# Attention pair of a two-layer decoder step: TensorE's order changed, key pages multiplied later, the last sample's values loaded into the key buffer

### Which function is being tuned?

```python
def sb_attend(q, k, v, bias, q_pos, k_pos):
    z = einsum('bqhd,bkhd->bhqk', q, k) * scale + bias
    mask = k_pos < q_pos
    log_not = where(mask, log_sigmoid(-z), 0.0)
    after = cumsum(log_not, reverse=True) - log_not
    a = where(mask, exp(log_sigmoid(z) + after), 0.0)
    return einsum('bhqk,bkhd->bqhd', a, v)

q, k, v = qkv_project(h, w_qkv, q_gain, k_gain)      # RMS norm of q and k by head; 16 heads of 64
op = sb_prompt(q, k, v, bias)                        # 512 prompt tokens against themselves
past_k = cache_k[page_table]                         # 4 pages of 128 keys for each of 8 samples
past_v = cache_v[page_table]
os_ = sb_attend(qs, [past_k, ks], [past_v, vs], bias, q_pos, k_pos)
x += [op, os_] @ w_o
```

### What was edited?

On TensorE the v transposes (`v_turned`) move from the end of the pair before to between the scores of units 2, 3 and unit 4; unit 4's two halves get a PSUM bank each, without the wait between them (`z_half`). All four k chunks run ahead of the first `turned`, `sample_values` goes into the middle of them, `k_sums` goes ahead of `turned(3)`, and `k_turned` ahead of chunk 7. VectorE and ScalarE lists follow: the v slab is split after the weights, and `v_evac` opens the pair. GpSimd multiplies the key pages of sample b only after the weights of pair b-1 (`a_ok`); VectorE sums them in that pair. The value pages of the last sample are loaded into the key buffer `kc`, and samples 6 and 7 are finished within the last pair. The weights `aw` get two buffers; `ls` and `sps` move into unused columns of `w_raw`. The diff, cut to its core (what is left out: renumbered semaphores, the two buffers of `aw`, declarations):

```diff
-        USES = 2 * UNITS + 2
-        OS, OUT = 2 * UNITS, 2 * UNITS + 1
+        TURNED = UNITS + 1
+        OS = TURNED + UNITS
+        OUT = OS + 1
+        USES = OUT + 1
...
-            return bank(b + 2, OS)[:, 0:KD]
+            return bank(min(b + 2, NP - 1), OS)[:, 0:KD]
...
+            for hp in range(2):
+                for c in range(2):
+                    kv(hp, c)
...
+            def next_keys(b):
+                sp.wait_ge(kq_ok, PG * b)
+                q_spread(b)
+                for g in range(PG):
+                    sp.wait_ge(zs_ok, 5 * (b - 1) + g + 1)
+                    k_page(b, g)
             for hp in range(NP):
+                if hp + 2 < NP:
+                    kv(hp + 2, 0)
+                elif hp + 2 == NP:
+                    load_slab(sp, n0 + 3 * NP, 0, slab_src(io["attn_w_o"][0], 0), KD)
                 if hp >= 2:
                     sp.wait_ge(sv_mm, hp - 1)
                     for g in range(PG):
                         v_page(hp - 1, g)
-                for c in range(2):
-                    if hp + 2 < NP:
-                        kv(hp + 2, c)
-                    elif hp + 2 == NP:
-                        load_slab(sp, n0 + 3 * NP + c, c, slab_src(io["attn_w_o"][0], c), KD)
-                if hp + 1 < NP:
+                if hp + 2 < NP:
+                    kv(hp + 2, 1)
+                elif hp + 2 == NP:
+                    load_slab(sp, n0 + 3 * NP + 1, 1, slab_src(io["attn_w_o"][0], 1), KD)
+                if hp == 0:
+                    next_keys(1)
+                if hp + 2 < NS:
+                    next_keys(hp + 2)
+                elif hp + 2 == NS:
                     for g in range(PG):
-                        sp.wait_ge(zs_ok, 9 * hp + g + 1)
-                        k_page(hp + 1, g)
-                    sp.wait_ge(kq_ok, PG * hp + PG)
-                    q_spread(hp + 1)
-            sp.wait_ge(sv_mm, NS - 1)
-            for g in range(PG):
-                v_page(NS - 1, g)
+                        sp.wait_ge(zs_ok, 5 * (NS - 1) + g + 1)
+                        page_of(io["cache_v"], kc, k_cache_in, NS - 1, g)
...
+            def scores_last(hp):
+                for hd in range(2):
+                    bank_free(hp, 4 + hd)
+                for hd in range(2):
+                    r = slice(hd * HD, hd * HD + HD)
+                    pe.matmul(bank(hp, 4 + hd)[:, 0:2 * P], q_all[r, hp, P:2 * P], k_f[r, 0:2 * P], start=True, stop=False)
+                for hd in range(2):
+                    ins = pe.matmul(bank(hp, 4 + hd)[:, P:2 * P], ident_b[:, :], before_b[:, :], start=False, stop=True)
+                ins.then_inc(z_mm, 1)
...
+                v = vc if b < NS - 1 else kc
                 for g in range(PG):
-                    pe.wait_ge(v_cache_in[g], 16 * b + 16)
+                    if b < NS - 1:
+                        pe.wait_ge(v_cache_in[g], 16 * b + 16)
+                    else:
+                        pe.wait_ge(k_cache_in[g], 16 * NS + 16)
                 for c in range(2):
                     for g in range(PG):
...
-            v_turned(0)
             pe.wait_ge(const_ok, 10)
-            for hp in range(NP):
-                more = hp + 1 < NP
+            for hp in range(NP - 1):
                 scores(hp, (0, 1))
                 scores(hp, (2, 3))
+                v_turned(hp)
+                scores_last(hp)
+                chunk(hp, 0)
+                chunk(hp, 1)
                 if hp >= 2:
                     pe.wait_ge(vt_ok, 2 * hp + 2)
-                    if not more:
-                        pe.wait_ge(kt_ok, 2 * hp + 2)
-                        pe.wait_ge(zs_ok, 9 * hp)
                     sample_values(hp - 2)
-                scores(hp, (4,))
-                chunk(hp, 0)
-                chunk(hp, 1)
+                chunk(hp, 2)
+                chunk(hp, 3)
                 turned(hp, 0)
                 turned(hp, 1)
-                chunk(hp, 2)
-                chunk(hp, 3)
                 turned(hp, 2)
+                k_sums(hp + 1)
                 turned(hp, 3)
                 chunk(hp, 4)
-                if more:
-                    k_sums(hp + 1)
                 turned(hp, 4)
                 chunk(hp, 5)
                 if hp >= 2:
...
                 chunk(hp, 6)
                 output_b(hp)
                 sample_sums(hp)
+                k_turned(hp + 1)
                 chunk(hp, 7)
-                if more:
-                    k_turned(hp + 1)
-                    v_turned(hp + 1)
-            pe.wait_ge(zs_ok, 9 * NS)
-            for b in (NS - 2, NS - 1):
-                sample_values(b)
-                pe.wait_ge(o_lo_ok, NP)
-                sample_output(b)
+            hp = NP - 1
+            scores(hp, (0, 1))
+            scores(hp, (2, 3))
+            v_turned(hp)
+            scores_last(hp)
+            chunk(hp, 0)
+            chunk(hp, 1)
+            pe.wait_ge(vt_ok, 2 * hp + 2)
+            sample_values(hp - 2)
+            chunk(hp, 2)
+            chunk(hp, 3)
+            turned(hp, 0)
+            turned(hp, 1)
+            pe.wait_ge(sv_ok, 2 * hp - 2)
+            sample_sums(hp)
+            turned(hp, 2)
+            turned(hp, 3)
+            chunk(hp, 4)
+            turned(hp, 4)
+            pe.wait_ge(zw_ok, 4 * NS)
+            sample_values(hp - 1)
+            sample_output(hp - 2)
+            output_a(hp)
+            chunk(hp, 5)
+            chunk(hp, 6)
+            output_b(hp)
+            sample_output(hp - 1)
+            sample_values(hp)
+            chunk(hp, 7)
+            sample_output(hp)
...
             k_squares(0)
+            split_hi(act, n0 + NP + 2, (n0 + NP) // 2 + 1, 0)
             k_factor(0)
+            act.preload_act_table_set(SIGMOIDS)
             q_copied()
             k_tokens(0)
-            split_hi(act, n0 + NP + 2, (n0 + NP) // 2 + 1, 0)
-            v_tokens(0)
-            split_hi(act, n0 + NP + 3, (n0 + NP) // 2 + 1, 1)
-            act.preload_act_table_set(SIGMOIDS)
-            for hp in range(NP):
-                more = hp + 1 < NP
-                for u in range(UNITS):
-                    sigmoids(hp, u)
+            def next_v(hp):
+                split_hi(act, n0 + NP + 2 * hp + 3, (n0 + NP) // 2 + hp + 1, 1)
+            def pair_out(hp):
+                act.wait_ge(o_mm, hp + 1)
+                act.activation(o_hi[:, ds(hp, 1), 0:TP].rearrange("p a t -> p (a t)"), bank(hp, OUT),
+                               ACT.Copy).then_inc(o_hi_ok, 1)
+            for hp in range(NP - 1):
+                sigmoids(hp, 0)
+                sigmoids(hp, 1)
+                v_tokens(hp)
+                sigmoids(hp, 2)
+                sigmoids(hp, 3)
+                sigmoids(hp, 4)
+                next_v(hp)
+                k_squares(hp + 1)
                 turned(hp, 0)
+                split_hi(act, n0 + NP + 2 * hp + 4, (n0 + NP) // 2 + hp + 2, 0)
                 turned(hp, 1)
-                if more:
-                    k_squares(hp + 1)
-                    split_hi(act, n0 + NP + 2 * hp + 4, (n0 + NP) // 2 + hp + 2, 0)
                 turned(hp, 2)
+                act.preload_act_table_set(LOG_EXP)
+                k_factor(hp + 1)
                 turned(hp, 3)
+                if hp:
+                    sample_exp(hp - 1)
+                sample_softplus(hp)
+                act.preload_act_table_set(SIGMOIDS)
                 turned(hp, 4)
                 if hp >= 2:
                     sample_hi(hp - 2)
-                act.preload_act_table_set(LOG_EXP)
-                if hp:
-                    sample_exp(hp - 1)
-                if more:
-                    k_factor(hp + 1)
-                sample_softplus(hp)
-                if more:
-                    act.preload_act_table_set(SIGMOIDS)
-                act.wait_ge(o_mm, hp + 1)
-                act.activation(o_hi[:, ds(hp, 1), 0:TP].rearrange("p a t -> p (a t)"), bank(hp, OUT),
-                               ACT.Copy).then_inc(o_hi_ok, 1)
-                if more:
-                    split_hi(act, n0 + NP + 2 * hp + 5, (n0 + NP) // 2 + hp + 2, 1)
-                    k_tokens(hp + 1)
-                    v_tokens(hp + 1)
-            sample_exp(NS - 1)
-            sample_hi(NS - 2)
-            sample_hi(NS - 1)
+                pair_out(hp)
+                k_tokens(hp + 1)
+            hp = NP - 1
+            sigmoids(hp, 0)
+            sigmoids(hp, 1)
+            v_tokens(hp)
+            sigmoids(hp, 2)
+            sigmoids(hp, 3)
+            sigmoids(hp, 4)
+            next_v(hp)
+            act.preload_act_table_set(LOG_EXP)
+            sample_softplus(hp)
+            sample_exp(hp - 1)
+            for u in range(4):
+                turned(hp, u)
+            sample_exp(hp)
+            turned(hp, 4)
+            sample_hi(hp - 2)
+            sample_hi(hp - 1)
+            pair_out(hp)
+            sample_hi(hp)
...
+            def next_k(hp):
```

(134 more changed lines are left out.)

12 lines of the change are left out of this document (4 added, 8 removed).

### What does the profiler show before the change?

The page is one execution under the profiler, slowest core; times in us unless marked ns, Lnnn a source line. Parts: engine busy times, 40 slices in busy tenths (PEclk is TensorE's granted clock), DMA queues, the critical chain, the costliest instruction groups (busy, mean ns, idle before and its releaser), DMA issues.

```text
span 2346.8 us, 43539 instructions
## 1 busy us (share of the span) xinstructions
PE 2224.6 (95%) x18009; PEld 2117.6 (90%) x18009; DVE 1088.3 (46%) x1241; ACT 753.1 (32%) x1011; POOL 212.7 (9%) x129
## 2 busy tenths in 40 slices
PE   7999999978887999999999999999799899999998
PEld 7999999956665999999999999999675799999998
DVE  5444433367775344443345444433633544444344
ACT  4222222455554332222234222222211532222223
POOL 2000000032341200000101000000400100000100
PEclk9999999989999999999999999999899999999999
DMA  3333332444654233333222333333443233333322
GB/s 111 91 94 92 96 97 76 135 127 156 197 186 144 83 91 94 94 93 99 86 76 87 95 92 89 103 86 88 112 116 94 66 91 89 89 89 101 98 70 82
DMA packets 380347, 237.98 MB, mean 101 GB/s; under 512 B 10091, under 2 KB 363851, under 8 KB 380265
## 3 DMA queue, kind: packets, MB, share of 16 engines
q1 hardware_dynamic: 371560, 232.56, 33.8%
q10 hardware_dynamic: 8704, 4.26, 0.6%
HBM read 220.36 MB, written 7.53 MB: 97 GB/s over the span
## 4 chain that ended last, share of the span: by engine, by line
PE 64%; SPq 3%; DVE 2%; ACT 2%; issue 1%; DMA 1%; ACTq 0%; DVEq 0%
PE ps L242 59%; SPq L1407 2%; PE ps L1458 2%; PE ps L1793 1%; DVE w_lo L231 1%; DVE sg_m L1254 0%; ACT sg_m L1112 0%; ACT sg_p L1116 0%; PE ps L924 0%; SPq L1419 0%; DMA g<-g_pad 0%; PE ps L1504 0%; ACT w_hi L227 0%; DVE zs L1268 0%; DMA vc<-in_cache_v 0%
## 5 line engine op out<-in xcount | busy, mean ns | idle before, releaser
L242 PE MATMUL ps<-h_hi,w_hi 128*128 128x260 f32 x3712 | 759.3, 286 | 4.6 <-DVE h_lo L259 4.6
L242 PE MATMUL ps<-h_hi,w_lo 128*128 128x260 f32 x3712 | 751.8, 284 | 0.0
L242 PE MATMUL ps<-h_lo,w_hi 128*128 128x260 f32 x3712 | 750.5, 284 | 0.0
L227 ACT ACTIVATE w_hi<-w_raw 128x1024 fp32r<-128x1024 f32 (+1 forms) x314 | 353.5, 1126 | 1158.2 <-PE ps L242 1106.7
L242 PEld LDWEIGHTS ps<-h_hi,w_hi 128*128 128x128 f32 x3712 | 577.6, 190 | 8.4 <-issue 3.9
L242 PEld LDWEIGHTS ps<-h_hi,w_lo 128*128 128x128 f32 x3712 | 576.3, 190 | 0.0
L242 PEld LDWEIGHTS ps<-h_lo,w_hi 128*128 128x128 f32 x3712 | 574.8, 189 | 0.0
L231 DVE TENSOR_TENSOR w_lo<-w_raw,w_hi 128x1024 fp32r<-128x1024 f32 (+1 forms) x316 | 431.0, 1364 | 278.1 <-ACT w_hi L227 277.7
L242 PE MATMUL ps<-a_hi,w_hi 128*128 128x260 f32 x1408 | 283.7, 283 | 0.0
L242 PE MATMUL ps<-a_hi,w_lo 128*128 128x260 f32 x1408 | 283.1, 282 | 0.0
L242 PE MATMUL ps<-a_lo,w_hi 128*128 128x260 f32 x1408 | 282.5, 282 | 0.0
(11 more groups left out here) (207 smaller groups left out, 1631.0 us busy)
## 6 DMA issues: line engine op xcount, KB each, us to landing
w_raw<-in_ffn_wg SPq DMA_DIRECT2D x88, 512.0 KB, 3.8
w_raw<-in_ffn_wu SPq DMA_DIRECT2D x88, 512.0 KB, 3.8
w_raw<-in_ffn_wd SPq DMA_DIRECT2D x64, 704.0 KB, 4.4
kc<-in_cache_k SPq DMA_DIRECT2D x32, 512.0 KB, 4.5
vc<-in_cache_v SPq DMA_DIRECT2D x32, 512.0 KB, 5.4
w_raw<-in_attn_w_qkv SPq DMA_DIRECT2D x24, 512.0 KB, 6.7
g<-g_pad SPq DMA_DIRECT2D x128, 67.0 KB, 2.1
w_raw<-in_ple_w_gate SPq DMA_DIRECT2D x16, 512.0 KB, 3.7
```

What stands on the lines that cost most here:

```text
L227: act.activation(w_hi[:, j, 0:cols], w_raw[:, j, 0:cols], ACT.Copy).then_inc(slab_hi, 1)
L242: ins = pe.matmul(out[:, b_, :], a[:, j, w], b[:, k0 + k, b_ * HALF:(b_ + 1) * HALF], start=(first and k == kts[0] and n == 0), stop=(last ...
```

### How long did it take before?

| | before |
|---|---|
| time, median of 3 runs | 2349.74 us |
| the profiled execution's own time | 2348.76 us |
| its span | 2346.8 us |
| mean granted clock of TensorE | 0.981 |
| TensorE busy over the span | 2224.6 us (95%) |
| VectorE / ScalarE / GpSimd busy | 1088.3 / 753.1 / 212.7 us |
| TensorE busy, 652.8 to 686.8 us (one pair) | 28.38 of 34.00 us |
| TensorE busy, 748.2 to 769.3 us (after the last pair) | 10.83 of 21.10 us |

### Did it help?

The edit saved 1.2% of the run time.

The changed kernel took 2325.36 us (median of 4 runs, 2319.69 to 2327.04) beside 2351.84 us of the kernel before (4 runs). The ratio is 0.9883, with a 95% interval of 0.9861 to 0.9905: about 26 us, or 1.2%, faster. The profiled execution took 2326.73 us, with a span of 2324.8 us (before 2346.8 us) at the same mean granted clock, 0.981.

A forecast was written before the change was run, and what follows sets the result against it. The prediction took TensorE to bound the kernel, with gaps in attention. Seven pairs (21 us), the end after the last pair (9 us) and startup (4 us) sum to 34 us: 2349.7 - 34 = 2316 us, range 2300 to 2336 us.

The forecast's parts named there:

- Middle pairs, 3 us each: TensorE's gaps in a middle pair, 5.6 us: 3 us expected to go in each of seven pairs, 21 us.
- The running products undisturbed at 1.7 us: VectorE's first two running products in a pair: 6.06 us beside GpSimd's key page multiplies, 1.7 us expected without them.
- The key norm's wait should shrink: TensorE's wait for the squares ahead of the key norms, 11.4 us, expected to shrink as the k product is finished sooner.
- The key transposes wait for the page weights, 0.5 us a pair: A new TensorE wait: `k_turned` waits for the page weights, perhaps 0.5 us a pair.
- The first pair, 3 us as a pair and 4 us of startup: First pair: 3 us as one of seven pairs, and perhaps 4 us from less startup ahead of the first running products.
- After the last pair, 9 us: After the last pair: the 6.82 us transfer wait and idle around it go, work stays inside the pair; 9 us gained.
- The strongest way to the other side: VectorE's k slab split, normed key and evacuation each wait out a 2.8 us multiply: about 2375 us if unhidden; slower 0.07.

### Why was the prediction right in its total and wrong in a term?

Forecast were 2316 us, from 34 us gained; measured was 2325.36 us, about 26 us gained, in the range of 2300 to 2336 us. That the total fell there is in part luck, as one term missed by 11.8 us and two others were too small by 4.7 us together.

The main cause of the measured outcome is that GpSimd waits with its key page multiplies until the weights of the pair are made. With that wait taken out alone the kernel took 2342.45 us, and its six middle pairs 203.9 us, where they take 184.9 us with it and took 204.9 us before the change.

- *Middle pairs, 3 us each.* Measured 20.0 us in six, 3.3 us each: right in size, but not by gaps alone. TensorE's gaps shrank from 33.9 to 19.9 us, 2.3 us a pair, and its busy time from 171.0 to 165.0 us, 1.0 us a pair, which the prediction put at nothing; the scores of unit 4, whose halves now run side by side, took 1.77 us a pair before and 0.93 us after. The cause was half right. The prediction gave the gain to two things together, GpSimd's multiplies out of the way of the running products, and more TensorE work ahead of the first transposes. Only the first gains. With TensorE's old order of k chunks and transposes put back the six middle pairs took 182.5 us, 2.4 us less. That step of the prediction failed: with GpSimd's wait out, the chunks moved forward cut TensorE's waits for weights from 13.3 to 3.9 us in six pairs, but the key sums then waited 22.7 us, where they had waited for nothing, and TensorE's busy time was 6.5 us longer at a lower clock (0.90 for 0.96).
- *The running products undisturbed at 1.7 us.* They take 2.38 us. The row from which the 1.7 us were worked out, 1.26 us for a "128x384" group of two, is one scan of 384 and one of 128 columns, 512 in all and not 768. A group of timeline rows is named for its first form. The relief is 3.7 us and not over 4 us.
- *The key norm's wait should shrink.* It rose, from 11.4 to 20.5 us in all. The k product is finished sooner, which was to shorten it, but VectorE reaches its evacuation only after all five weights and the low part of the v slab, and between the last k chunk and `k_sums` TensorE has only three sets of transposes. The step looked at TensorE's list, and it is VectorE's that ends last here.
- *The key transposes wait for the page weights, 0.5 us a pair.* Measured 3.6 us in seven: right.
- *The first pair, 3 us as a pair and 4 us of startup.* This is the term that failed, by 11.8 us: the first pair went from 39.5 to 44.3 us. The startup did shrink: TensorE's wait for sigmoids and weights there fell from 11.1 to 7.6 us, 3.5 us for the 4 us forecast. What failed is the gain of the pair itself. TensorE's wait at the key sums rose from 0.5 to 8.4 us, as VectorE makes all five weights, splits the v slab and sums sample 0's four pages (4.58 us) before it evacuates the k product. A wait of 1.1 us for sample 0's sums is new as well. The prediction did not see that this pair now carries two samples: GpSimd is busy 21.39 us in it, for 11.44 us before. With the evacuation moved ahead of the page sums alone the wait at the key sums fell to 3.7 us, but that for sample 0's sums rose to 6.8 us, and the pair took 47.1 us. With the multiplies of both samples cut to 64 columns it took 35.6 us. So the multiplies cost 8.7 us of the pair as it now is. Sample 0's ran in this pair before the change too and their cost there was not measured, so how the 4.8 us lost divide between the multiplies and VectorE's longer list stays open.
- *After the last pair, 9 us.* Measured 11.7 us. The two samples' work found room inside the pair, and 3.6 us belong to the values loaded ahead (with the old buffer TensorE waits 3.15 us again).
- *The strongest way to the other side* was that three operations of the k chain would each wait out one of the moved multiplies, 8.5 us a pair. Two of the three do: the k slab's split takes 2.90 us for 1.22 us and the normed key 2.53 us for 0.76 us, 3.5 us a pair together; the evacuation, which reads PSUM, took its 0.69 us beside a multiply. It costs TensorE little: all its waits at the key transposes behind this chain are 3.6 us in seven pairs. By the order of the lists, TensorE has chunks and outputs between the key sums and the key transposes, and the split is needed only in the next pair.
- The sum of the terms by trace is 26.9 us: 20.0 + 11.7 - 4.8. The profiled spans differ by 22.0 us, as the untouched rest was 4.9 us longer in that one execution.

### What carries over to other kernels?

Where GpSimd and VectorE both work on tensors in SBUF, look at when GpSimd runs and not only at how long: put its work where VectorE's collided operations have slack, behind the chain that TensorE waits for. A wait for weights that goes away doesn't say which of two edits took it; undo each alone before keeping both. Cost the first and the last turn of a software pipeline by themselves, since a stage moved one turn earlier comes twice in the first.

### What did the runs show of the hardware?

An operation of VectorE with two inputs in SBUF that comes while a GpSimd multiply runs stands still until the multiply ends, even when it is small. End of the first pair in the changed kernel:

```profile
515.48 2.36 POOL L1441 TENSOR_TENSOR kc<-kc,p_tok 128x1024 f32<-128x1024 f32 x1
515.63 2.24 DVE L1346 TENSOR_TENSOR runs<-w_raw 128x16 f32<-128x16 f32 x1
517.79 0.16 DVE L1347 COPY runs<-w_raw 128x16 f32<-128x16 f32 x1
517.90 0.17 DVE L1349 TENSOR_TENSOR runs<-runs,w_raw 128x16 f32<-128x16 f32 x1
```

An add of 16 columns took 2.24 us and ended at 517.87 us, 0.03 us after the multiply; the same form took 0.17 us right after it. The operation that started first was not held: a slab split that began at 627.60 us, 0.21 us ahead of a run of multiplies, took its usual 1.22 us. The page sums, a reduction of one input, took 1.2 us beside GpSimd or not, and an evacuation from PSUM with one SBUF input took 0.69 us. This agrees with the Trainium skill, "SBUF — State Buffer", section "Who interferes with whom": a VectorE instruction with two SBUF inputs contends with a GpSimd instruction that reads SBUF, one with at most one such input outside the two-port modes does not, and a `tensor_reduce` never does on trn2. The busy time of such an engine in a profile holds its standing still: VectorE's 37.63 us in the first pair became 23.70 us when nothing but GpSimd's columns were cut.

The second thing is that waits of TensorE can cost more than themselves. In the six middle pairs TensorE's waits sum to 19.9 us in the changed kernel and to 30.3 us with GpSimd's wait taken out, 10.4 us more. TensorE's busy time for the same matmuls rose as well, by 8.5 us, at a mean granted clock of 0.90 for 0.96, that is with a larger part of the stretch at the lower of its two levels (1.2 and 2.4 GHz). The two make up 18.9 of the 19.0 us by which these pairs were longer. The slower matmuls stood right behind the waits. With GpSimd's wait out, TensorE waited 3.0 to 5.1 us ahead of the key sums of a middle pair, and in five of the six pairs their four matmuls then took 2.10 us, at a granted clock of 0.50. In the changed kernel it waited 1.9 to 2.7 us, and they took 1.14 or 1.15 us at full clock in three pairs and 1.5 to 1.9 us at 0.57 to 0.71 in the other three. The length of that one wait does not decide it by itself: behind waits of 1.87 and 1.88 us they took 1.94 and 1.14 us. How the waits are spread may count as well, which two traces suggest and nothing proves. Both without GpSimd's wait, TensorE's old order had 2.5 us more idle time in the six pairs than the new one, and 6.5 us less busy time, at 0.96 for 0.90. No run tested what lowers the clock.
